# Two expert sizes in place of three, a full-width fifth down tile, and paced down weights of the dense mixer

**Profile.** The page is one execution under the profiler, slowest core; times in us unless marked ns, Lnnn a source line. Parts: engine busy times, 40 slices in busy tenths (PEclk is TensorE's granted clock), DMA queues, the critical chain, the costliest instruction groups (busy, mean ns, idle before and its releaser), DMA issues.

```text
span 4542.7 us, 74154 instructions; the slowest of 8 cores (4459.0 to 4542.7 us)
## 1 busy us (share of the span) xinstructions
PE 4118.1 (91%) x24809; PEld 2205.5 (49%) x24809; DVE 1776.7 (39%) x3318; ACT 1876.8 (41%) x2751; POOL 991.5 (22%) x1087
## 2 busy tenths in 40 slices
PE   5998999999799998998999999959989999898995
PEld 2544433344344444444434344547738647465671
DVE  4666666632222224666666622521202112111134
ACT  4677788832231213777788822311101101011112
POOL 0122333333200000122332333321111211111201
PEclk8999999999999999999999999979999999999997
DMA  5001111032653341000211032539869777686887
GB/s 128 1 13 24 30 47 35 26 70 39 131 151 82 89 89 42 8 8 23 43 42 33 32 61 36 140 61 164 152 109 163 147 141 137 116 142 125 170 183 208
DMA packets 116483, 391.08 MB, mean 86 GB/s; under 512 B 19184, under 2 KB 30960, under 8 KB 97904
## 3 DMA queue, kind: packets, MB, share of 16 engines
q0 software_dynamic: 65008, 275.09, 34.1%
q1 hardware_dynamic: 51072, 110.65, 7.4%
HBM read 576.98 MB, written 49.61 MB: 138 GB/s over the span
## 4 chain that ended last, share of the span: by engine, by line
PE 76%; issue 6%; ACT 6%; DMA 5%; DVE 5%; POOL 1%; DVEq 0%; SPq 0%; ACTq 0%; POOLq 0%
PE ps L2178 17%; PE ps L2201 10%; PE ps L1551 7%; PE ps L1743 7%; PE ps L764 4%; PE ps L785 4%; PE ps L1566 4%; PE ps L1765 3%; ACT PT L977 3%; PE ps L786 3%; PE ps L834 2%; DMA yt<-yst,mtab_t 2%; PE ps L765 2%; PE ps L800 1%; PE ps L1636 1%
## 5 line engine op out<-in xcount | busy, mean ns | idle before, releaser
L977 ACT ACTIVATE PT<-ps 128x1024 bf16<-128x1024 f32 x1024 | 1022.9, 1034 | 282.2 <-PE ps L765 282.0
L2178 PE MATMUL ps<-xgT,wgu_t 128*128 128x256 bf16 (+1 forms) x7168 | 850.7, 283 | 92.8 <-issue 59.6
L2178 PEld LDWEIGHTS ps<-xgT,wgu_t 128*128 128x128 bf16 x7168 | 709.8, 99 | 234.2 <-issue 97.6
L2201 PE MATMUL ps<-wdn_t,aT 128*128 128x512 bf16 (+1 forms) x2072 | 513.6, 383 | 2.8 <-DVE yst L2291 2.8
L2250 ACT ACTIVATE sge<-ps 128x304 f32<-128x304 f32 x448 | 166.8, 421 | 758.5 <-PE ps L2178 744.4
L2315 DVE TENSOR_TENSOR aT<-ps,sge 128x304 bf16<-128x304 f32 x448 | 192.1, 470 | 660.0 <-PE ps L2178 660.0
L1551 PE MATMUL ps<-hT,wm_t 128*128 128x512 bf16 x1536 | 362.9, 379 | 0.0
L2201 PEld LDWEIGHTS ps<-wdn_t,aT 128*128 128x128 bf16 (+1 forms) x2072 | 180.2, 98 | 322.7 <-issue 182.3
L1743 PE MATMUL ps<-hT,wf_t 128*128 128x512 bf16 x1408 | 304.7, 379 | 0.0
L1578 ACT ACTIVATE sg<-ps,vec 128x512 bf16<-128x512 f32 x192 | 131.7, 687 | 353.6 <-PE ps L1551 352.9
L1551 PEld LDWEIGHTS ps<-hT,wm_t 128*128 128x128 bf16 x1536 | 150.3, 98 | 181.3
(11 more groups left out here) (294 smaller groups left out, 6395.5 us busy)
## 6 DMA issues: line engine op xcount, KB each, us to landing
wgu_t<-wE POOLq DMA_DIRECT2D x112, 1024.0 KB, 9.7
wdn_t<-wEd POOLq DMA_DIRECT2D x112, 512.0 KB, 6.7
wf_t<-wF POOLq DMA_DIRECT2D x22, 1024.0 KB, 8.6
ropeAt<-ropeA SPq DMA_DIRECT2D x40, 512.0 KB, 4.1
wm_t<-wM POOLq DMA_DIRECT2D x48, 384.0 KB, 4.5
xrb<-x SPq DMA_DIRECT2D x19, 512.0 KB, 6.5
xra<-x SPq DMA_DIRECT2D x16, 512.0 KB, 9.7
x<-xrb SPq DMA_DIRECT2D x16, 512.0 KB, 10.5
```

Of the source, the lines that this page charges most:

```text
L977: e.activation(out=t.PT[sl % 3][:], in_=src, func=AF.Exp, scale=scale).then_inc(s.ex.h, 1)
L2178: ins = e.matmul(ps[banks[2 * v + i]][:, 0:b - a], wv[:, v, c, k, :], t.xgT[:, k, a:b], start=(k == 0), stop=(k == 7))
L2201: ins = e.matmul(ps[DN_BANKS[half][i]][0:w, :], t.aT[:, 4 * q + c, at:at + w], wv[:, c, :], start=(q == 0 and c == 0), stop=(q == 6 and c ...
```

**Old kernel.**

| | before |
|---|---|
| median time (3 runs) | 4545.47 us (4541.8 to 4556.61) |
| time of the profiled execution | 4544.36 us |
| its span, slowest core (core 3) | 4542.7 us |
| spans of the eight cores | 4459.0 to 4542.7 us |
| TensorE busy | 4118.1 us, 91% |
| gate and up matmuls, L2178 | 7168, busy 850.7 us in the page's group |
| down matmuls, L2201 | 2072, busy 513.6 us |
| chain that ended last | PE 76%, issue 6%, ACT 6%, DMA 5%, DVE 5% |

**Task.**

```python
def swiglu(h, wg, wu, wd):
    return (jax.nn.silu(h @ wg) * (h @ wu)) @ wd

def moe_ffn(h, w_router, w_e_gate, w_e_up, w_e_down):
    logits = jnp.einsum('btd,de->bte', h.astype(jnp.float32), w_router.astype(jnp.float32))
    top_v, top_i = lax.top_k(logits, TOP_K)          # TOP_K = 2, N_EXPERTS = 8
    top_w = jax.nn.softmax(top_v, axis=-1)
    gate = jnp.einsum('btk,btke->bte', top_w, jax.nn.one_hot(top_i, N_EXPERTS, dtype=jnp.float32)).astype(h.dtype)
    out = jnp.zeros_like(h)
    for e in range(N_EXPERTS):
        out = out + gate[..., e:e + 1] * swiglu(h, w_e_gate[e], w_e_up[e], w_e_down[e])
    return out

# for each layer i, T = 2048, D_MODEL = 1024, D_FF = 2816, D_FF_EXPERT = 3584:
    x = x + token_mixer(rmsnorm(x, g_mix[i]), ...)   # ends with m @ w_out
    h = rmsnorm(x, g_ffn[i])
    x = x + (swiglu(h, ...) if i % 2 == 0 else moe_ffn(h, ...))
```

**Modification.** Three things are changed. Experts with more than 512 tokens all run the block for 608; the block for 560 is gone, and with it one of two nested branches. Each tile of the down projection takes 128 stationary columns, the fifth one too: its last columns belong to the next chunk or to a pad of 80 that is set to zero, and the rows that they give are not stored. The eleven pieces of the dense mixer's down weights are no longer issued at once behind the third gate piece: three wait for the fourteenth tile of the output projection, and the others go one with each of gate pieces 3 to 10.

```diff
--- before.py
+++ after.py
@@ -23,7 +23,8 @@
 CAP = 608
 CAPT = (CAP + 127) // 128
 HALF = CAP // 2
-LEVELS = ((512, 256), (560, 256), (CAP, HALF))
+LEVELS = ((512, 256), (CAP, HALF))
+AT_PAD = 80
 SLOTS = 2048
 OVER = (SLOTS - CAP) // 3
 BATCHES = ((0, 4), (4, 4), (8, 4), (12, 3), (15, 1))
@@ -402,8 +403,9 @@
 
     t.wgu = ring("wgu_t", 2, [128, 4096], BF16, 89536, 8192) + [at("wgu_t2", [128, 4096], BF16, 175552)]
     t.wdn = [at(f"wdn_t{i}", [128, 2048], BF16, o_) for i, o_ in enumerate((155072, 159168, 167360, 171456, 189440))]
-    t.aT = at("aT", [128, DFFE // 128, CAP], BF16, 105920)
-    t.xgT = at("xgT", [128, 8, CAPT * 128], BF16, 139968)
+
+    t.aT = at("aT", [128, DFFE // 128 * CAP + AT_PAD], BF16, 105920)
+    t.xgT = at("xgT", [128, 8, CAP], BF16, 140160)
     t.sge = ring("sge", 2, [128, 512], F32, 150208, 2048) + [at("sge2", [128, 512], F32, 183744)]
     t.mtab = ring("mtab_t", 2, [128, CAPT, 4], I32, 185792, 96)
     t.ygt = ring("ygt", 4, [128, 512], F32, 193536, 2048)
@@ -413,7 +415,7 @@
     t.gain3 = at("gain3", [128, D], F32, 163264)
 
     t.ytl = [at(f"ytl{i}", [128, 512], F32, o_) for i, o_ in enumerate(
-        [89536 + 2048 * i for i in range(8)] + [139968 + 2048 * i for i in range(7)] + [206848 + 2048 * i for i in range(5)])]
+        [89536 + 2048 * i for i in range(8)] + [140160 + 2048 * i for i in range(7)] + [206848 + 2048 * i for i in range(5)])]
 
 
 def latent_plan(l):
@@ -1816,9 +1818,11 @@
         if wi >= 3:
             e.wait_ge(s.fg.h, s.fg.at(4 * (wi - 3) + 3))
         e.dma_start(out=t.wf[wi % 3][:], in_=dr["wF"][wi % 11]).then_inc(s.wf[wi % 3].h, 16)
-        if wi == 2:
-
-            for g in range(11):
+
+        if 2 <= wi <= 10:
+            if wi == 2:
+                e.wait_ge(s.po.h, s.po.at(13))
+            for g in range(3) if wi == 2 else range(wi, wi + 1):
                 e.dma_start(out=t.wd[:, 2 * g:2 * g + 2, :], in_=dr["wFd"][g]).then_inc(s.wd.h, 16)
 
     e.wait_ge(s.fg.h, s.fg.at(87))
@@ -2026,9 +2030,11 @@
     e.wait_ge(s.rv.h, n)
     load = ps[7][:, 64:72]
     e.tensor_reduce(out=r["m1"][:, 0:1], in_=load, axis=AX.X, op=ALU.max).then_inc(s.rv.h, 1)
-    e.tensor_scalar(out=r["t8"][:, 0, :], in0=load, scalar1=float(LEVELS[0][0]), scalar2=None, op0=ALU.is_gt).then_inc(s.rv.h, 1)
+
+    e.wait_ge(s.cast.h, s.cast.at(14))
+    e.memset(t.aT[:, DFFE // 128 * CAP:], 0.0).then_inc(s.rv.h, 1)
     e.wait_ge(s.rv.h, n + 2)
-    e.scalar_tensor_tensor(out=t.level[:], in0=load, scalar=float(LEVELS[1][0]), in1=r["t8"][:, 0, :], op0=ALU.is_gt, op1=ALU.add).then_inc(s.rdone.h, 1)
+    e.tensor_scalar(out=t.level[:], in0=load, scalar1=float(LEVELS[0][0]), scalar2=None, op0=ALU.is_gt).then_inc(s.rdone.h, 1)
     e.tensor_scalar(out=t.flag[:], in0=r["m1"][:, 0:1], scalar1=float(CAP), scalar2=None, op0=ALU.is_gt).then_inc(s.rdone.h, 1)
 
 
@@ -2082,6 +2088,11 @@
         e.dma_start(out=dr["h3"][TT(tt), :], in_=t.hbr[tt % 3][:]).then_inc(s.h3[tt % 3].h, 16)
 
 
+
+
+def at_cols(t, ch, a, b):
+
+    return t.aT[:, ch * CAP + a:ch * CAP + b]
 
 
 def gu_load(K, e, n):
@@ -2193,12 +2204,11 @@
                     e.wait_ge(*copied(s, ex + 1, 3))
             for c in range(4):
                 for i in range((m + 127) // 128):
-                    w = min(128, m - i * 128)
                     if half == 1 and q == 0 and c == 0 and i >= 3:
                         e.wait_ge(*left(s, ex, 0, i - 3))
                     hh = h if m < CAP else m
                     at = i * 128 if i * 128 < hh else HALF + i * 128 - hh
-                    ins = e.matmul(ps[DN_BANKS[half][i]][0:w, :], t.aT[:, 4 * q + c, at:at + w], wv[:, c, :], start=(q == 0 and c == 0), stop=(q == 6 and c == 3))
+                    ins = e.matmul(ps[DN_BANKS[half][i]][:], at_cols(t, 4 * q + c, at, at + 128), wv[:, c, :], start=(q == 0 and c == 0), stop=(q == 6 and c == 3))
             ins.then_inc(s.ed.h, 1)
             if half == 0 and q < CAPT and ex + 1 < NEXP:
                 tokens_pe(K, e, ex + 1, q)
@@ -2215,13 +2225,10 @@
         tokens_pe(K, e, 0, i)
     for ex in range(NEXP):
         size = e.value_load(t.level[0:1, ex:ex + 1])
-        with e.If(size > 1):
-            expert_pe(K, e, ex, *LEVELS[2])
+        with e.If(size > 0):
+            expert_pe(K, e, ex, *LEVELS[1])
         with e.Else():
-            with e.If(size > 0):
-                expert_pe(K, e, ex, *LEVELS[1])
-            with e.Else():
-                expert_pe(K, e, ex, *LEVELS[0])
+            expert_pe(K, e, ex, *LEVELS[0])
 
 
 def experts_act(K, e):
@@ -2312,7 +2319,7 @@
                 e.wait_ge(s.es.h, s.es.at(n))
                 if i == 0:
                     e.wait_ge(s.eg.h, s.eg.at(2 * C + 1))
-                e.tensor_tensor(out=t.aT[:, ch, i * HALF:i * HALF + HALF], in0=ps[GU_BANKS[ch % 2][2 + i]][:, 0:HALF], in1=t.sge[n % 3][:, 0:HALF], op=ALU.mult).then_inc(s.ea.h, 1)
+                e.tensor_tensor(out=at_cols(t, ch, i * HALF, i * HALF + HALF), in0=ps[GU_BANKS[ch % 2][2 + i]][:, 0:HALF], in1=t.sge[n % 3][:, 0:HALF], op=ALU.mult).then_inc(s.ea.h, 1)
             if ex == NEXP - 1 and ch % 2 and ch >= 5:
                 first_rows(ch - 5)
                 first_rows(ch - 4)
@@ -2539,7 +2546,7 @@
                 for c in range(4):
                     for i in range(4):
                         w = over_rows(i)
-                        ins = e.matmul(ps[i][0:w, :], t.aT[:, 4 * q + c, i * 128:i * 128 + w], wv[:, c, :], start=(q == 0 and c == 0), stop=(q == 6 and c == 3))
+                        ins = e.matmul(ps[i][0:w, :], at_cols(t, 4 * q + c, i * 128, i * 128 + w), wv[:, c, :], start=(q == 0 and c == 0), stop=(q == 6 and c == 3))
                 ins.then_inc(s.odq.h, 1)
     e.wait_ge(s.oy.h, s.oy.at(8 * 24 - 1))
     e.wait_ge(s.ore.h, s.ore.at(1))
@@ -2568,7 +2575,7 @@
             C = 28 * n + ch
             e.wait_ge(s.osi.h, s.osi.at(C))
             e.wait_ge(s.ogu.h, s.ogu.at(2 * C + 1))
-            e.tensor_tensor(out=t.aT[:, ch, 0:OVER], in0=ps[1][:, 0:OVER], in1=t.sge[0][:, 0:OVER], op=ALU.mult).then_inc(s.oat.h, 1)
+            e.tensor_tensor(out=at_cols(t, ch, 0, OVER), in0=ps[1][:, 0:OVER], in1=t.sge[0][:, 0:OVER], op=ALU.mult).then_inc(s.oat.h, 1)
         for half in range(2):
             e.wait_ge(s.odq.h, s.odq.at(14 * n + half * 7 + 6))
             if n or half:
```

**Predicted.** Layer 0's token-mixer output stage was taken as bound by transfers, the experts by TensorE. On the slowest core -24 - 59 + 44 - 22 = -61 us gave 4484 us, range 4450 to 4518.

**After the run.** New time over old: 0.9857, so faster.

The changed kernel takes 4484.56 us (median of 4 runs, 4475.87 to 4486.36). Its ratio to the kernel before is 0.9857, with a 95% interval of 0.9831 to 0.9883, so it is 1.4% faster. The profiled execution took 4486.36 us and core 3 is again the slowest.

The account below looks back on a forecast made before the run.

Parts of the forecast that it names:

- The later start of the down weights: Layer 0's token-mixer output stage: starting the down-weight pieces later removes 24 us of TensorE's 32.3 us wait behind VectorE.
- The narrow tile: Expert down projections: 48-column matmuls take 0.429 us against 0.217; 11.9 us an expert, 59 us gained over five experts.
- 128 columns make it fast: Fifth down tile of large experts: with 128 stationary columns each matmul should fall from 0.429 to 0.217 us.
- The wider gate and up: Gate and up stage of five experts: computing 608 tokens where 560 were computed costs 44 us.
- The pauses: Before experts: skipping one unused size's code per transition returns about 5 us four times after large experts, some at start: 22 us.
- The way to slower: Experts: 0.429 us comes from elsewhere, pauses stay, 44 us of wider columns meet 24 us gained; near 4565 us, slower 0.04.

**Why the prediction was right.**

The prediction, 4484 us in 4450 to 4518, was met at 4484.56 us. **The main cause:** on the slowest core the fifth down tile of the five large experts went from 48 stationary columns to 128, out of a slow form (-59.7 us), the output projection stage of layer 0 lost its collision with the dense mixer's down weights (-28.3), and one block of code less is skipped on the way to an expert (-19.3 in the pauses of experts 1 to 7, -4.4 before expert 0). Against these stand 48 more columns in gate and up (+44.1), waits for weights (+4.4) and a longer tail (+8.3).

- **The later start of the down weights: 24 us forecast, 28.3 measured.** The step was that TensorE waits 32.3 us there behind VectorE, VectorE behind residual rows, and these behind the down weights; 24 of the 32.3 were to go. Right in kind: VectorE's wait for residual rows fell from 50.0 to 13.6 us, and with all eleven pieces issued at once again the stage went from 74.0 to 105.0 us and the ratio to 0.9917. In size it was helped by luck: TensorE's wait gave 21.7 us (10.6 stayed where 8 had been kept back), and 6.6 came from a term that the forecast did not have, the same 368 matmuls being busy 63.4 us in place of 70.0 while the mean granted clock of the stage rose from 0.88 to 0.93 of full speed (2.4 GHz, the other level being 1.2). And it is not the queues that are shared, as the forecast had it: the profile lists the residual rows under one queue, issued by SyncE, and the weights under another, issued by GpSimd. What they share is the 16 DMA engines, busy 0.94 of the stage before and 0.85 after; the loads of residual rows landed in 5.7 us where they had taken 11.4 (medians).
- **The narrow tile: 59 us forecast, 59.7 measured.** The reading behind it, one long run of matmuls with the narrow ones and one without, gave the right price, 0.429 against 0.217 us, though it is paid at the switches into and out of the narrow tile and not by the narrow matmul alone. The step to "128 columns make it fast" was too strong. With the tile at 96 columns the changed kernel's ratio was the same (0.9858 against 0.9857). What did it was to leave 48 columns behind: in a run with widths of 48, 64, 80, 96 and 128 columns a half took 35.70, 35.89, 29.73, 29.73 and 29.73 us. Merging 560 into 608 leaves 48 behind by itself. Given the merge, the padding is worth nothing; given the padding, the merge is close to nothing. The kernel before already showed it: the one expert of 608 on core 4 had a 96-column tile and took 29.73 us for a half (134 of its matmuls are in the trace). The prediction read only core 3.

```profile
3724.64 29.73 PE L2201 MATMUL ps<-wdn_t,aT 128*128 128x512 bf16 x134 [0.43 <-DVE yst L2291]
```

- **The wider gate and up: 44 us forecast, 44.1 measured.** The difference of two rows, 512 and 560 tokens, carried over to the next 48 columns.
- **The pauses: 22 us forecast, 23.7 measured.** The step was that one block of code less is skipped at each transition between experts, worth about 5 us behind a large expert and some at the start. Right, with one row misread. The pauses after large experts fell by 21.8 us in four transitions (17.71 to 11.51, 11.47 to 4.46, 11.98 to 7.24, 16.40 to 12.53). Those after small experts, where 1.37 us was taken for the skip of one block, did not fall at all (24.3 to 26.8 us in three). There the wait behind it, for the last finished rows to leave PSUM, sets the start (7.1 to 10.2 us after). That skipped code is the cause, and not the stores or the weights, is shown by a block added to the changed kernel that no expert enters: pauses of 62.6 us became 86.7, all of the rise behind large experts, and the kernel some 25 us slower.
- **What was missed: 12.7 us the other way.** The last expert's faster halves, worth 11.9 us, were mostly lost. VectorE empties the last down tiles only after it has added 16 row pieces, whose loading starts when the rows of the first half have been stored; its waits for these 16 came to 12.8 us after and 8.6 before. In its timeline before and after, the copies of the last tiles follow the end of TensorE's products (4490.87 and 4424.70) by 3.2 and 11.9 us:

```profile
4494.02 1.40 DVE L2291 TENSOR_SCALAR yst<-ps,mtab_t 96x512 f32<-96x512 f32 x2
```

```profile
4436.57 2.06 DVE L2298 TENSOR_SCALAR yst<-ps,mtab_t 96x512 f32<-96x512 f32 x3
```

  The other 4.4 us are waits for gate and up weights, 2.4 before and 6.7 after; that the shorter stage draws the same bytes in less time is a likely reason, which no run isolates. These misses were set off by the transfers (4.3 us more than forecast), the pauses (1.7), the narrow tile (0.7) and some 3 us in stretches for which the forecast had no term, so that the forecast's -61 became -57.9 in the profile. The main mechanisms were right; that the misses cancel and the median lies within 1 us of the forecast is luck.
- **The way to slower did not come.** It needed the tile's cost to come from elsewhere than its width and the pauses to stay; each was tested alone, and neither held: half downs took 35.7 to 35.9 us only with 48 or 64 columns, and the pauses followed the skipped code.

Whether the merge itself pays is left open. With 560 back and 128 columns the kernel took 4471 and 4489 us beside 4476 to 4486: 40.4 us of columns saved, 24.4 us of pauses, 4.4 before expert 0 and 3.5 of waits for weights paid, 7.6 us left in the trace's expert stage and the pause before it.

**What to carry to other kernels.**

When several changes come together, price each by a pair of rows that differ in that one thing, and look at the other cores for a row that tells apart two readings of the same cost; here core 4 had it. Look for stationary tiles of 64 columns or fewer among full ones: pad them or choose the work's size so that the last tile is wider. A specialised block of code is not free when it is not run, so count what its skipping costs at each entry, and look whether another wait covers it there, as the one for finished rows did here behind small experts; and when a stage gets faster, ask what in the stage behind it arrives at its own pace.

**What the runs showed of the hardware.**

- Between full tiles a matmul with 48 or 64 stationary columns made the run of matmuls 0.21 to 0.22 us longer than one with 80, 96 or 128 columns, which takes 0.217 us of it, all with 512 moving columns in bf16. The step lies between 64 and 80. The cost falls on both sides of the narrow tile: it starts 0.309 us after the full one before it, and the full one behind it 0.329 us (48 columns) or 0.336 us (64) after it, where full ones are 0.216 apart. The loads of both start late, after 0.42 and 0.23 us of idle, while with 80 columns and more the load runs beside the matmul before.
- The Trainium skill ("TensorEngine Tiling (Array Packing)", Tiling Modes and Performance Considerations) ties column tiling to stationary widths of 64 or fewer and says that a change of tiling mode drains the engine. The place of the step agrees with it, and so does a price at both switches; that this kernel's narrow matmuls run in such a mode is not shown by any run here.
- The Trainium skill ("TensorE: Matmul & The Clock Gate", Weight-path perf modes) has fast weight loads for exactly 128 columns. The loads' own durations agree, 98 ns for 128 columns against 123 for 96; the issue of the matmuls does not depend on it here, 0.217 us for both.
- One more block of expert code to skip cost 4.9 us before the first expert and, between two large experts, 8.0 us (4.46 to 12.45) and 5.2 us (7.24 to 12.44). Behind small experts it cost nothing that shows (26.8 to 27.0 us in three).
- In the output projection stage the same 368 matmuls were busy 70.0 us at a mean granted clock of 0.88 and 63.4 us at 0.93.
